# Both feed-forward stages of a hybrid backbone: twenty pairs of input tiles as seven block products

**Profiler page.** The page is one execution under the profiler, slowest core; times in us unless marked ns, Lnnn a source line. Parts: engine busy times, 40 slices in busy tenths (PEclk is TensorE's granted clock), DMA queues, the critical chain, the costliest instruction groups (busy, mean ns, idle before and its releaser), DMA issues. The chain is left out here.

```text
span 3293.9 us, 37847 instructions
## 1 busy us (share of the span) xinstructions
PE 3142.9 (95%) x14662; PEld 2506.0 (76%) x14662; DVE 1802.1 (55%) x2632; ACT 913.8 (28%) x1047; POOL 464.7 (14%) x426
## 2 busy tenths in 40 slices
PE   7999997999768999999999999999989999999999
PEld 6788854555656888888888887778768888888887
DVE  5767465675885344444444456677782433323333
ACT  4211144444112221111111112578752211111111
POOL 1000013777221100000000012000032000000000
PEclk7999997999889999999999999999999999999999
DMA  5454300003112112222222221211122111111112
GB/s 198 158 185 149 132 1 1 1 1 124 73 45 109 42 52 77 77 76 76 76 76 76 83 90 48 84 41 32 45 79 83 45 46 50 51 45 51 45 51 76
DMA packets 72620, 234.78 MB, mean 71 GB/s; under 512 B 9831, under 2 KB 19431, under 8 KB 70856
## 3 DMA queue, kind: packets, MB, share of 16 engines
q1 hardware_dynamic: 47784, 168.85, 14.8%
q0 software_dynamic: 14240, 50.94, 4.7%
q10 hardware_dynamic: 10496, 13.63, 1.2%
HBM read 207.70 MB, written 25.69 MB: 71 GB/s over the span
## 5 line engine op out<-in xcount | busy, mean ns | idle before, releaser
L259 PE MATMUL bank<-h_pair,w_hi 128*128 128x512 f32 (+1 forms) x2064 | 532.8, 383 | 0.9 <-ACT ss_first L2256 0.9
L245 DVE TENSOR_TENSOR w_lo<-w_raw,w_hi 128x1024 fp32r<-128x1024 f32 x191 | 238.4, 1249 | 419.5 <-ACT w_hi L239 418.7
L259 PEld LDWEIGHTS bank<-h_pair,w_hi 128*128 128x128 f32 x2064 | 377.3, 188 | 77.9 <-issue 1.3
L239 ACT ACTIVATE w_hi<-w_raw 128x1024 fp32r<-128x1024 f32 x191 | 200.8, 1052 | 642.1 <-PE bank L259 261.5
L275 PE MATMUL bank<-h_pair,w_hi 128*128 128x512 f32 x1344 | 366.8, 394 | 0.0
L2012 DVE SCALAR_TENSOR_TENSOR x<-bank,c_mods,x 128x1024 f32<-128x1024 f32 (+1 forms) x280 | 273.8, 1007 | 103.6 <-PE bank L259 100.5
L259 PE MATMUL bank<-h_pair,w_lo 128*128 128x512 f32 (+1 forms) x1032 | 305.1, 382 | 0.0
L275 PEld LDWEIGHTS bank<-h_pair,w_hi 128*128 128x128 f32 x1344 | 227.9, 188 | 43.4
L259 PEld LDWEIGHTS bank<-h_pair,w_lo 128*128 128x128 f32 x1032 | 189.0, 188 | 38.3
L275 PE MATMUL bank<-h_pair,w_lo 128*128 128x512 f32 x672 | 208.3, 391 | 0.0
L275 PE MATMUL bank<-hid_pair,w_hi 128*128 128x512 f32 x704 | 193.0, 395 | 0.0
(11 more groups left out here) (434 smaller groups left out, 5447.9 us busy)
## 6 DMA issues: line engine op xcount, KB each, us to landing
w_raw<-in_weights SPq DMA_DIRECT2D x194, 512.0 KB, 3.3
ada_rows<-in_ada_rows POOLq DMA_DIRECT2D x86, 256.0 KB, 3.8
ada_early<-in_ada_early SPq DMA_DIRECT2D x48, 256.0 KB, 3.1
c_rows<-in_ada_rows POOLq DMA_DIRECT2D x42, 256.0 KB, 3.9
ada_w<-in_ada_w SPq DMA_DIRECT2D x16, 512.0 KB, 16.9
u_scratch<-uc POOLq DMA_DIRECT2D x12, 640.0 KB, 3.5
spec_lat<-f_spec ACTq DMA_DIRECT2D x4, 1792.0 KB, 7.2
h_spec<-spec_lat SPq DMA_DIRECT2D x2, 3584.0 KB, 12.9
```

The costliest lines, as they stand in the source:

```text
L239: e.activation(k.w_hi[s][:, :], k.w[s][:, :], ACT.Copy).then_inc(k.split_hi[s], 1)
L245: e.tensor_tensor(k.w_lo[s][:, :], k.w[s][:, :], k.w_hi[s][:, :].bitcast(F32), ALU.subtract).then_inc(k.split_lo[s], 1)
L259: mm = e.matmul(out[:, c:c + m], w[:, c1:c1 + P], x[:, c:c + m], start=(first and kk == 0 and n == 0), stop=(last and kk == kt - 1 and n = ...
```

**Old kernel.**

| quantity | value |
| --- | --- |
| time, median of 3 runs | 3295.48 us (3294.86 to 3296.53) |
| span of the profiled execution | 3293.9 us |
| TensorE (PE) busy over the span | 3142.9 us (95%), 14662 matmuls |
| VectorE (DVE), ScalarE (ACT), GpSimd (POOL) busy | 1802.1, 913.8, 464.7 us |
| PE busy from 1400 to 1600 us (first feed-forward stage) | 200.00 of 200 us, clock 1.00 |
| PE busy from 2700 to 2900 us (second feed-forward stage) | 200.00 of 200 us, clock 1.00 |
| DVE busy in the same two stretches | 99.53 and 67.41 us |

**Reference program.**

```python
def swiglu(h, w_in, w_out):
    gate, up = jnp.split(h @ w_in, 2, axis=-1)
    return (jax.nn.silu(gate) * up) @ w_out
...
        x_lat = x_lat + m_lat[5] * swiglu(modulate(rmsnorm(x_lat, norm2_g[i]), m_lat[3], m_lat[4]),
                                          ffn_w_in[i], ffn_w_out[i])
        if need_ctx:
            x_ctx = x_ctx + m_ctx[2] * y_ctx
            x_ctx = x_ctx + m_ctx[5] * swiglu(modulate(rmsnorm(x_ctx, norm2_g[i]), m_ctx[3], m_ctx[4]),
                                              ffn_w_in[i], ffn_w_out[i])
```

**Modification.** In each feed-forward stage the first two hidden tiles are computed as before, in pieces of half the tokens. For the other twenty, gate and up weights are one matrix of two by two blocks (gate or up, first or second half of the width), and the input is one of two by two quarters (half of the width, half of the tokens). The four result blocks come from seven block products in place of eight, by sums of blocks: the sums of the input quarters are made once per stage by VectorE, those of the weights for each pair by GpSimd, those of the products for each pair by VectorE. A block product is 4 tiles of width times 3 passes over half the tokens: 640 tokens in two pieces of 320 in the first stage, 512 in one piece in the second. Each of the seven weight blocks has its own buffer for a high and a low half.

The quarters take up the room of x, so x is stored to DRAM by the stage ahead and read back after the block products. The hidden tiles are stored to DRAM as well, and all output products come after all input products, in 11 groups that read two hidden tiles each. The products of the first stage go through `product` (512, 512 and 256 columns) and `joined` is removed. The row sums of the modulation weights move into the pairs, eight to a pair, loaded through SyncE's queue into two buffers. Semaphores of earlier stages are cleared and given back.

```diff
-PHASES = [Phase("ev_in", 9, 9), Phase("ev_out", 4, 4), Phase("ffn0", FFN_PAIRS, GROUPS * 6),
-          Phase("rg_in", RT, 3 * RT), Phase("rg_out", KT, KT // 2), Phase("ffn1", FFN_PAIRS, GROUPS * 6)]
+PHASES = [Phase("ev_in", 9, 9), Phase("ev_out", 4, 4), Phase("ffn0", FFN_PAIRS, GROUPS * KT // 2),
+          Phase("rg_in", RT, 3 * RT), Phase("rg_out", KT, KT // 2), Phase("ffn1", FFN_PAIRS, GROUPS * KT // 2)]
...
-def joined(k, e, s, out, kt, pair, at=0, stride=P):
-
-
-    tail = out[:, LAT:LAT + 2 * CTX].rearrange("p (h c) -> p h c", h=2)
-    for kk in range(kt):
-        c1, first, last = at + kk * stride, kk == 0, kk == kt - 1
-        high, low, x = k.w_hi[s][:, c1:c1 + P], k.w_lo[s][:, c1:c1 + P], pair[:, :, kk, :]
-        e.matmul(tail, high, x[:, :, LAT:T], start=first, stop=False)
-        e.matmul(out[:, LAT:T], low, x[:, 0, LAT:T], start=False, stop=last)
-        for n, (w, half) in enumerate(((high, 0), (high, 1), (low, 0))):
-            for c, m in CHUNKS[LAT]:
-                mm = e.matmul(out[:, c:c + m], w, x[:, half, c:c + m], start=(first and n == 0), stop=(last and n == 2))
-    return mm
...
+class Seven:
+
+
+
+
+    ORDER = ("b11", "t3", "t2", "t1", "b21", "t4", "b22")
+    BANK_OF = (0, 1, 2, 3, 0, 1, 3)
+    OPENS = (True, True, True, True, False, False, False)
+
+    QUARTER = ((0, 5), (4, 6))
+
+    def __init__(self, k, layer):
+        self.tokens = T if layer == 0 else LAT
+        self.half = h = self.tokens // 2
+        self.banks, self.cols = (1, h) if h <= BANK else (2, h // 2)
+        self.kh = kh = KT // 2
+        room = kh * T
+        homes = (H0, H0 + room, X0 + room, X0, H0 + 3 * room, H0 + 2 * room, R0)
+        tiles = lambda name, at, dt: k.at(f"{name}{layer}", at, [P, kh, h], dt)
+        self.q_hi = [tiles(f"{name}_hi", at, F32R) for name, at in zip(self.ORDER, homes)]
+        self.q_lo = [tiles(f"{name}_lo", at + kh * h, F32R) for name, at in zip(self.ORDER, homes)]
+        self.q_raw = [tiles(f"{name}_raw", at + kh * h, F32) for name, at in zip(self.ORDER, homes)]
...
+    def bank(self, k, j):
+        b = self.BANK_OF[j] * self.banks
+        return k.bank[:, b:b + self.banks, 0:self.cols]
+
+    def pieces(self, k, j):
+        b = self.BANK_OF[j] * self.banks
+        return [(k.bank[:, b + n, 0:self.cols], n * self.cols) for n in range(self.banks)]
...
+    PLAIN = 2
+    LAST = HT - PLAIN - 1
+    s0 = w0 + PLAIN
+    out_pair = w0 + HT
...
+            def load_a(s, n):
+                if n:
+                    e.wait_ge(s_lo_done, 7 * n + (0, -1)[s])
+                else:
+                    e.wait_ge(k.split_lo[s], s0)
+                e.dma_start(k.w[s][:, :], d["weights"][s0 + n, s]).then_inc(k.w_full[s], 16)
...
+            def load_row(j):
+                if j >= 2:
+                    e.wait_ge(late_used, used0 + j - 1)
+                e.dma_start(late[j % 2][:, :], d["ada_rows"][j if j < 2 * LATE else j - 2 * LATE]).then_inc(late_landed[j % 2], 16)
+
+            load_next(k, e, w0)
+            if spread_rows:
+                e.wait_ge(k.stat_full, norm.n + 1)
+                for j in range(2):
+                    load_row(j)
+            store_plain(0)
+            for s in (1, 0):
+                load_a(s, 0)
+            store_plain(1)
+            for s in (1, 0):
+                load_a(s, 1)
+            for n in range(LAST):
+                if spread_rows and n:
+                    for j in range(PER_PAIR * (n - 1) + 2, min(PER_PAIR * n + 2, ops)):
+                        load_row(j)
+                store(n, 0)
+                load_a(1, n + 2)
+                load_a(0, n + 2)
+                store(n, 1)
+            for g in range(2):
+                e.wait_ge(p_done, 7 * LAST + g + 1)
+                load_hid(g)
+            e.wait_ge(p_done, 7 * LAST + 4)
+            for part in range(3):
+                load_x(part)
+            for h in range(2):
+                store(LAST, h)
+            for g in range(GROUPS):
+                if g + 1 < GROUPS or not last:
+                    load_next(k, e, out_pair + g)
+                if g + 2 < GROUPS:
+                    e.wait_ge(k.acc_full[1], full(a0 + 4 * g + 3))
+                    load_hid(g + 2)
...
+            def sums(n, first=False):
+                for s in range(2):
+                    e.wait_ge(k.w_full[s], of(n, 16, 16 * (s0 + 1)))
+                if not first:
+                    e.wait_ge(s_lo_done, of(n, 7, -3))
+                e.tensor_tensor(f.s1[:, :], f.a21, f.a22, ALU.add).then_inc(s_done, 1)
+                e.wait_ge(s_done, of(n, 4, 1))
+                e.tensor_tensor(f.a21, f.a11, f.a21, ALU.subtract).then_inc(s_done, 1)
+                e.wait_ge(s_done, of(n, 4, 2))
+                e.wait_ge(s_lo_done, of(n, 7, 1))
+                e.tensor_tensor(f.a11, f.s1[:, :], f.a11, ALU.subtract).then_inc(s_done, 1)
+                e.wait_ge(s_done, of(n, 4, 3))
+                e.wait_ge(s_lo_done, of(n, 7, 5))
+                e.tensor_tensor(f.a12, f.a12, f.a11, ALU.subtract).then_inc(s_done, 1)
...
+            def pair(n, first=False):
+                for j in range(7):
+                    e.wait_ge(s_lo_done, of(n, 7, j + 1))
+                    if first and j in (0, 2):
+                        e.wait_ge(plain_free[j // 2], 2)
+                        if j == 2 and spread_rows:
+                            spread_c(0, 6)
+                    if first and j == 3 and spread_rows:
+                        e.wait_ge(c_copied, 2)
+                    if j == 4:
+                        e.wait_ge(head, of(n, 1, 1))
+                    if j == 5:
+                        e.wait_ge(mix, of(n, 7, U7))
+                        if first and spread_rows:
+                            spread_c(1, 4)
+                    if j == 6:
+                        e.wait_ge(mix, of(n, 7, C22))
+                    if not first:
+                        if j == 0:
+                            e.wait_ge(gate, of(n, 2, -1))
+                        if j == 1:
+                            e.wait_ge(mix, of(n, 7, C21 - 7))
+                        if j == 3:
+                            e.wait_ge(mix, of(n, 7, C12 - 7))
+                    opens = f.OPENS[j]
+                    for kk in range(KH):
+                        if first and j in AT:
+                            e.wait_ge(t_lo_done, AT[j] + kk + 1)
+                        c1 = kk * P
+                        for p, (a, b) in enumerate(((f.s_hi[j], f.q_hi[j]), (f.s_lo[j], f.q_hi[j]), (f.s_hi[j], f.q_lo[j]))):
+                            for out, c in f.pieces(k, j):
+                                mm = e.matmul(out, a[:, c1:c1 + P], b[:, kk, c:c + f.cols], start=(opens and kk == 0 and p == 0),
+                                              stop=(kk == KH - 1 and p == 2), skip_group_check=not opens)
+                    mm.then_inc(p_done, 1)
+                if first and spread_rows:
+                    e.wait_ge(c_copied, 4)
+
+            plain_ahead()
+            plain_behind()
+            pair(0, True)
+            with e.Fori(0, LAST) as i:
+                pair((i, 1))
+            for g in range(GROUPS):
+                e.wait_ge(hid_lo_done, HG * (g + 1))
+                rhs = lambda kk: (hid_hi[g % 2][:, kk, :], hid_lo[g % 2][:, kk, :])
                 for m in range(KT):
                     s = m % 2
                     if m % half == 0:
-                        e.wait_ge(k.split_lo[m // half], at[0] + 1)
-                    e.wait_ge(k.acc_free[s], at[1] + (m // 2 + 1))
-                    if both:
-                        mm = joined(k, e, m // half, k.acc[s], HG, hid_pair[buf], at=m % half * P, stride=half * P)
-                    else:
-                        mm = product(k, e, m // half, k.acc[s], HG, rhs, tokens, at=m % half * P, stride=half * P)
-                    mm.then_inc(k.acc_full[s], 1)
-
-            schedule(e, take_in, take_out)
+                        e.wait_ge(k.split_lo[m // half], out_pair + g + 1)
+                    e.wait_ge(k.acc_free[s], a0 + 4 * g + m // 2 + 1)
+                    if g == 0 and m == 0:
+                        e.wait_ge(gate, 2 * LAST + 1)
+                        e.wait_ge(mix, 7 * LAST + C21)
+                    if g == 0 and m == 1 and f.banks == 1:
+                        e.wait_ge(mix, 7 * LAST + C12)
+                    product(k, e, m // half, k.acc[s], HG, rhs, N, at=m % half * P, stride=half * P).then_inc(k.acc_full[s], 1)
...
+            def weights_hi(n, j, first=False):
+                if not first:
+                    e.wait_ge(p_done, of(n, 7, j - 6))
+                elif j >= 3:
+                    e.wait_ge(plain_full[(j - 3) // 2], 2)
+                if j in (0, 4, 5):
+                    e.wait_ge(k.w_full[j == 5], of(n, 16, 16 * (s0 + 1)))
+                else:
+                    e.wait_ge(s_done, of(n, 4, (None, 2, 3, 1, None, None, 4)[j]))
```

(245 more changed lines are left out.)

438 lines of the change are left out of this document (268 added, 170 removed).

**Estimate beforehand.** TensorE was taken to bound both feed-forward stages, busy in every microsecond of their steady stretches. The terms 54 + 50 - 7 - 14 - 10 give a gain of 73 us, so 3222 us, between 3180 and 3268.

**Outcome.** Faster: a run takes 2.7% less time than it did.

The kernel takes 3209.6 us (median of 4 runs, 3207.67 to 3211.17) where it took 3296.0 us beside it (median of 4). The ratio is 0.9734, with a 95% interval of 0.972 to 0.9748: 86 us less.

The account below looks back on a forecast made before the run.

Parts of the forecast that it names:

- Second stage, 54 us from twenty pairs: Second feed-forward stage: a pair needs 84 matmuls of 512 columns instead of 96, saving 2.72 us; twenty pairs give 54 us.
- First stage, 50 us from twenty pairs: First feed-forward stage: 168 matmuls of 320 columns at 0.15 us make a pair 25.2 us, from 27.7; twenty give 50 us.
- Output products, 5 us against the gain: Output products go from eight matmuls to nine, 1.76 against 1.73 us, 176 times: a loss of 5 us.
- Start of the block products, 14 us (and 2 for narrow pieces): Before the first block product, quarters and sums cost 8 and 6 us of waiting; ordinary pairs in narrow pieces cost 2 us.
- Waits in the steady pairs, 10 us: Steady pairs: 10 us lost where GpSimd's weight sums and VectorE's block sums are not ready before the sixth product.
- The chain that I feared: Steady pairs: load, two GpSimd sums of about 1.4 us and VectorE's queue just fit before the sixth product, 13.6 us in.
- Reload of x, hidden behind the last products: After the block products: reading x back should hide behind the last products; no time was put down for it.
- The way to the other side, weight loads that no longer hide: First stage: 188 ns weight loads stop hiding behind 320-column matmuls; pair 31.6 us, stage loses about 95 us, kernel near 3350.

**Why the prediction was right in sum, with three terms off.**

The forecast was a gain of 73 us, to 3222 us with a range of 3180 to 3268; the kernel gained 86 us, to 3209.6 us. The direction and its mechanism held, and three terms of the sum were off. The sum came out 13 us from the measured gain in part by luck: two terms were 10 and 7 us too pessimistic and one 9 us too optimistic, and some 6 us stood in no term.

The main cause of the gain is that TensorE, busy without a break in the steady part of both feed-forward stages, has one block product in eight less to do, and that nothing else holds the pairs back, but for the first pair of a stage and 3 us in a few late ones. A pair of hidden tiles fell from 27.6 to 24.64 us in the first stage and from 21.76 to 19.04 in the second, exactly the time of its matmuls in either. With one of the seven products computed twice, pairs took 28.16 and 21.76 us and the kernel 3324.2 us, so a product costs its full TensorE time and the new order of the work alone brings no gain (3296.0 us before).

- **Second stage, 54 us from twenty pairs: right.** 84 matmuls of 0.2267 us take 19.04 us, 2.72 less than 96 of them: 54.4 us.
- **First stage, 50 us from twenty pairs: too small.** I put a matmul of 320 columns at 0.15 us, between 512 and the 0.13 us for 256 that the mixed sequence of 512, 512 and 256 gave. Measured are 0.1467 us for 320 and, with all matmuls of the block products cut to 256 columns, 0.120 us. From 256 to 320 and from 320 to 512 each column adds 0.417 ns, one column per cycle at 2.4 GHz (granted clock 1.00), so in a stream of one width a matmul costs its columns (106.7, 133.3 and 213.3 ns) and about 13 ns; the 0.13 us of the mixed sequence doesn't carry over to it. With 0.1467 us a pair takes 24.64 us, and twenty give back some 60 us.
- **Output products, 5 us against the gain: right.** Nine matmuls take 1.76 us where eight took 1.73, 176 times.
- **Start of the block products, 14 us (and 2 for narrow pieces): too small.** From the norm to the first block product the two stages took 73.4 and 61.3 us. Before, the same norm took 12.2 and 8.7 us and two pairs take 55.2 and 43.5, so 15 us more went there; the first pairs were 5.2 and 4.4 us longer than the others. That is 25 us against 16. Of the 5.2 us, 3.4 are 32 small matmuls that prepare the row sums and that the kernel before made elsewhere; the rest of it are slower matmuls behind the 2.8 us wait. Of the 4.4 us, 2.7 are a wait for VectorE's sum of products and the rest again slower matmuls behind the 4.5 us wait. It is not one wait: with ScalarE's silu of the second ordinary tile moved ahead of its weight splits, the 4.5 us wait of the second stage went, and the sixth product of the same pair waited 7.7 us in place of 2.7, behind VectorE's queue.
- **Waits in the steady pairs, 10 us: too large, by a narrow margin.** They cost about 3 us, all in the first stage. The chain that I feared (load, two GpSimd sums, VectorE's queue) does just fit, as the timeline of a pair of the second stage shows: the sum of products is done at 2708.17, and the sixth product, which needs it, starts at 2708.74.

```profile
2707.48 0.69 DVE L2668 TENSOR_TENSOR c<-u,bank 128x512 f32<-128x512 f32 x1
...
2708.74 0.39 PE L2415 MATMUL bank<-t_hi,slot_hi 128*128 128x512 f32 x1
```

  With matmuls of 256 columns, which make the products shorter by 269 us in all, the pairs only fell to 17 to 19 us in the second stage and not at all in the pairs of the first that carry row sums (about 25 us), and the kernel took 3173.8 us.

- **Reload of x, hidden behind the last products: right.** TensorE's only wait behind the block products, 1.8 us, lies in the last group of output products of the first stage; in the second stage there is none.

- **The way to the other side, weight loads that no longer hide: it did not happen at this width.** The floor is real but lies lower: at 128 columns a matmul took 0.112 us where columns and 13 ns would be 0.067. Matmuls of a single column, each with its weight load, keep the same pace in the kernel after: in the norm of the recurrent stage 11 take 1.36 us and in that of the second feed-forward stage 16 take 1.92, 0.112 us for each of the five more. So up to 128 columns this floor doesn't depend on the columns. The 188 ns of a weight load's record are not its pace: the records overlap. The trace of the kernel before shows this already, with 40 matmuls of 128 columns, each with its weight load, in 4.63 us:

```profile
1127.45 4.63 PE L329 MATMUL bank<-c_ident,c_ones 128*128 128x128 f32 x40
```

  The Trainium skill's page "TensorE: Matmul & The Clock Gate", section "LDWEIGHTS (loading the stationary operand)", puts a weight load at its columns divided by 1.2 in nanoseconds, which for 128 columns is an estimate of 107 ns. At a granted clock of 1.00 the measured 0.112 us lie within 5% of it. At 0.50 the same matmuls stood 0.213 us apart, twice as long, so there the measurement decides and the figure doesn't hold as a pace.

The measured terms give 54 + 60 - 5 - 25 - 3 = 81 us, and the two stages gave back 87. Most of the rest lies in the first stage of the kernel before: TensorE took 920.0 us there from its first to its last matmul, where its 22 pairs and 11 groups of output products at 27.62 us each (three took 82.9 us) are 911.5. Of these 8.5 us, 3.3 are a wait for VectorE at the last group of output products, some 2 the slower matmuls right behind it, and 1.8 are 16 of the small matmuls for the row sums (they now stand in the first pair and are counted in the 25 us):

```profile
2056.04 0.73 PE L271 MATMUL bank<-hid_pair,w_hi 128*128 128x512 f32 x1 [3.31 <-DVE x L2012]
```

In the changed kernel the last group loses 3.0 us in the same way (a wait of 1.8 and slower matmuls), which leaves about 5 us. No run separated them.

**What to carry to other kernels.**

A product scheme with fewer multiplications pays in full when TensorE is the only limit: price it as matmuls left out times their start-to-start time, and check by computing one product twice that a pair grows by exactly that. Splitting tokens in half makes narrower matmuls; measure the width that results, for at 256, 320 and 512 columns a matmul cost its columns and 13 ns, and at 128 a floor of 0.112 us took over. Before fearing the length of a record, look in the trace for a stream that shows the pace. Look at the margin of the other engines as well: here the pairs are so close to VectorE's queue that a second saving on TensorE shows only in small part, as the 36 us from 269 us less matmul time tell. The sums have to be paid at the start of the stage, where only the two ordinary tiles run beside them (25 us over the two stages), and in the second stage moving one wait there only uncovered the next in the queue.

**What the runs showed of the hardware.**

The length of a wait is not all that it costs. After the wait of 4.5 us in the second stage the clock was down: TensorE's timeline shows the first matmuls 0.43 us apart, where they are 0.2267 later, and the window from 2576.4 to 2581.0 has a granted clock of 0.68 on average.

```profile
2576.49 0.76 PE L2415 MATMUL bank<-b_hi,slot_hi 128*128 128x512 f32 x1 [4.53 <-ACT sg_whole L2463]
2577.05 0.63 PE L2415 MATMUL bank<-b_hi,slot_lo 128*128 128x512 f32 x1
2577.48 0.63 PE L2415 MATMUL bank<-b_lo,slot_hi 128*128 128x512 f32 x1
...
2576.40:2581.00 4.60, 4.51 (x14) 3.64 (x15) 4.60 (x5) 1.86 (x4) 1.61 (x1) 0.68 0.29 114
```

With all block products cut to 128 columns the clock fell after a much shorter wait, and it stayed down. TensorE waited 0.82 us for VectorE, ran a dozen matmuls at the old pace (0.112 us), and was then at half of it:

```profile
1248.64 0.41 PE L2415 MATMUL bank<-t_hi,slot_hi 128*128 128x128 f32 x2 [0.82 <-DVE c L2668]
...
1250.35 0.63 PE L2415 MATMUL bank<-t_hi,slot_lo 128*128 128x128 f32 x2
```

From 1300 to 1900 us it was busy without a break, with a weight load for every short matmul, and stayed at 0.50 (1.2 GHz) with 0.213 us from matmul to matmul. The short wait alone doesn't account for it: the longest wait in the late pairs of the kernel with 320 columns was 0.9 us, and from 1500 to 1640 us its granted clock stayed at 1.00. What kept the clock down no run separated.

In the kernel after, VectorE's splits take twice as long while GpSimd adds weights. The timeline of VectorE and, last, of GpSimd in a pair of the second stage:

```profile
2702.30 1.31 DVE L2665 TENSOR_TENSOR slot_lo<-w_raw,slot_hi 128x512 fp32r<-128x512 f32 x1 [4.79 <-ACT slot_hi L2485]
...
2708.09 0.68 DVE L2665 TENSOR_TENSOR slot_lo<-w_raw,slot_hi 128x512 fp32r<-128x512 f32 x1
...
2711.66 0.69 DVE L2668 TENSOR_TENSOR c<-u,bank 128x512 f32<-128x512 f32 x1 [0.80 <-PE bank L2415]
...
2701.77 1.29 POOL L2319 TENSOR_TENSOR s_raw<-w_raw 128x512 f32<-128x512 f32 x1 [8.59 <-DMA w_raw<-in_weights]
...
2710.94 1.30 POOL L2327 TENSOR_TENSOR w_raw<-w_raw 128x512 f32<-128x512 f32 x1 [4.73 <-DVE slot_lo L2665]
```

The same split takes 1.31 us beside a GpSimd sum and 0.68 us alone; the 1.31 us end 0.55 us after the sum at 2703.06 does. A sum of products at 2711.66, which has one of its two inputs in PSUM (`bank`), takes 0.69 us beside the GpSimd sum at 2710.94. The Trainium skill's page "SBUF — State Buffer", section "Who interferes with whom", says that a VectorE instruction with two inputs in SBUF contends with a GpSimd instruction that reads SBUF; this trace agrees.
